# Sample attention over a resident cache in one piece instead of four rounds, in a two-layer decoder step on 8 cores

## The chip, the cores and the metric

One Trainium2 chip runs the program on all 8 cores, cores 0 to 3 on one die and 4 to 7 on the other. Every core does a different slice of the tokens and one of the eight sample sequences. The metric is the device time of the slowest core in microseconds.

## The reference, cut to what matters

The change lies in the first layer's mixer. For the one new token of each sample sequence it computes attention over 4096 past positions, 32 pages of 128 rows that a page table finds, and over itself:

```python
def mla_sample(...):
    q_lat = jnp.einsum('bshn,chn->bshc', q_nope, w_uk)
    ckv_past = pool_ckv[layer_idx, page_table].reshape(db, -1, A_KV_LORA)
    kpe_past = pool_kpe[layer_idx, page_table].reshape(db, -1, A_ROPE)
    sc_past = (q_lat . ckv_past + q_pe . kpe_past) * SM_SCALE
    sc_self = (q_lat . ckv + q_pe . kpe) * SM_SCALE
    p = softmax(concatenate([sc_past, sc_self]))
    o_lat = p[past] @ ckv_past + p[self] @ ckv
    return einsum('bshc,chv->bshv', o_lat, w_uv)
```

Beside it stand causal attention of 8 heads over the 512 prompt tokens, and the HGRN2 branch (a gated linear recurrence of 4 heads, in chunks). The three results go through one output projection. SwiGLU blocks lie before and behind; all is float32.

## The kernel before, in words

A core goes through: the first SwiGLU block (0 to about 380 us, weights by other buffers), the mixer of layer 0 (to about 642 us), and then three SwiGLU blocks and a convolution (to the end). From the mixer on, weights come as 131 **units** of up to 128x2048 f32 (1 MB), in the order of `T_UNITS`. A unit is loaded by SyncE's queue (`unit_load`, L619) into one of the raw slots, rounded to a high part by ScalarE (`unit_hi`, L606, into a slot of `HI_SLOT`), split into a low part in place by VectorE (`unit_lo`, L612), and used by TensorE in three products (L644 to L646), which free the slot. Units 0 to 11 are the mixer's input projections (ckv and k_pe, cq, f, i, q, g, two units each), 12 to 15 its output projection (`ab_out`), and the rest the weights behind it. Up to unit 15 only 5 raw slots exist (`MID_RAW`), from unit 16 on 14 (`ALL_RAW`), because the other nine lie over tiles of the mixer. SyncE issues the loads in one order, and a wait ahead of one load holds all behind it. `LAST_READ` says for each of the nine what must be done before its first load.

The cache pages are gathered by GpSimd (indirect DMA, 128x640 f32, 320 KB each, L771), into `PAGE_SLOT`: 29 places, of which 16 lie in the five raw slots. These 16 can be loaded once unit 11 (the last of g) is used, and units 12 and later can't be loaded until the pages there have been read. The last three pages take the places of the first three.

The **head loop** (TensorE from L1990 on, with copies on ScalarE from L998 and VectorE from L1459) has 10 steps. It interleaves by hand, in the same order on each engine:

- prompt attention, one head a step: scores (`s_mm`, L2001), mask, maximum and negated maximum on VectorE (L1464 to L1468), exponential on ScalarE (L1002), scaling on VectorE (L1490, L1492), four transposes on TensorE (L2014), a copy on ScalarE (L1008), values (`o_mm`, L1995);
- sample attention in 4 **rounds** of 8 pages (steps 0 to 4): scores of a round (`ss_mm`, L2042), maximum (L1485, L1487), exponential (L1019), two transposes (L2006), copy (L1473), values (`sv_mm`, L2029), copy into `o_all` (L1014), and then in `sample_steps` the weights that join four rounds and the token itself (`top_*`, `sum_step`, `sel_w`), with `latent_mm` (L1986) in step 9;
- HGRN2 in `hgrn_step`: per head a product (`kv_mm`, L1941, L1942) and six state updates on VectorE (L1430) in steps 2 to 5; in step 6 `g_turned` (L1946) and `ot_mm` (L1950, L1953), 52 small products; `o_summed` (L1959) in step 8; at the loop's end `o_gated` (L1507) and the rounding into `mix_hi` and `mix_lo` (L1039, L1509).

In step 6 ScalarE and VectorE also split units 12 and 13. Behind the loop TensorE multiplies units 12 and 13 (they need `mix_lo` of HGRN2), then the sample's values (`sample_mm`, L2062), then units 14 and 15, and layer norm and unit 16 follow. SyncE's queue waits for the third round's `sv_mm` before unit 12's load.

Ahead of the loop, behind the values of the prompt's keys (`values_mm`, L1874), TensorE does the recurrence's past state (`state_mm`, L1882), sums of logs by chunk (`chunk_mm`, L1886 to L1891), the sample query in latent form (`lat_mm`, L1899, w_uk), and the token's own key and score (L1905 to L1913).

Of the kernel before, what the change touches and what calls it, by code (L numbers as in the profile page):

```python
# [170 lines left out]
RAW_SLOT = [n % MID_RAW if n < N_MID else _later[(n - N_MID) % ALL_RAW] for n in range(N_T)]  # L171
# [4 lines left out]
HI_SLOT += [(1, 0, 2, 3)[n % 4] for n in range(N_T - N_MID)]  # L176
# [8 lines left out]
SK = 3  # L185
# [3 lines left out]
EACH = 2  # L189
ROUND = EACH * GROUPS  # L190
ROUNDS = PAGES // ROUND
PAGE_W = SK * P + KV_LORA
PAGE_SLOT = [0, 1, 2, 3, 4, *range(5, 21), 21, 22, 23, 24, 25, 26, 27, 28, 0, 1, 2]
RAW_PAGES = range(5, 21)
PAGE_QUARTER = ROUND // 2
assert len(PAGE_SLOT) == PAGES
# [3 lines left out]
for _name, _width in (("ident", P), ("ones", P), ("later", P), ("same", P), ("upto", 68), ("after", 68), ("pairs", 68), ("causal", 66),  # L200
# [10 lines left out]
        ("keys_mm", HEADS // 2), ("q_turned", 2), ("values_mm", BLOCKS), ("state_mm", 1), ("chunk_mm", 3), ("lat_mm", 1), ("own_turned", 1),  # L211
# [5 lines left out]
        ("ke_t_kept", 1), ("g_t_kept", 1), ("s_weighed", 1), ("o_squared", 1), ("o_log", 1), ("o_factor", 1)),  # L217
# [3 lines left out]
        ("v_kept", BLOCKS), ("q_s_ready", 1 + SK), ("own_k_ready", 1), ("qk_ready", 2), ("kd_ready", 1), ("self_max", 1), ("qe_t_kept", 1),  # L221
# [11 lines left out]
def build(nc, dram):  # L233
    ctx = ExitStack()
    with ctx:
# [55 lines left out]
        def R(n):  # L291
# [55 lines left out]
        pg22, pg28 = tiles_at(at_x + 5 * LAT * 4, at_x + 5 * LAT * 4 + 6144, *[(f"pg{i}", [P, PAGE_W]) for i in (22, 28)])
        pg_raw = tiles_at(raw_at[0], raw_at[0] + MID_RAW * U_B, *[(f"pg{i}", [P, PAGE_W]) for i in RAW_PAGES])
        pg = [pg0, pg1, pg2, pg3, pg4, *pg_raw, pg21, pg22, pg23, pg24, pg25, pg26, pg27, pg28]
        k_t, v_t, q_t, prob0, prob1, prob_t, s_prob = tiles_at(  # L350
            R(0), R(16), ("k_t", [NOPE + ROPE + 1, HEADS, SEQ]), ("v_t", [P, BLOCKS, HEADS * VDIM]), ("q_t", [NOPE + ROPE + 1, HEADS, W]),
            ("prob0", [WP, SEQ]), ("prob1", [WP, SEQ]), ("prob_t", [P, BLOCKS, WP]), ("s_prob", [P, EACH * P]))
# [23 lines left out]
        s_max, s_neg, s_sum, s_weight = (small[:, at:at + ROUNDS + 1] for at in (18, 27, 36, 45))  # L376
# [276 lines left out]
        def block_units(no, j):  # L653
# [7 lines left out]
        HI_AHEAD, LO_AHEAD = 4, 3  # L661

# [7 lines left out]
        LAST_READ = {5: (("sv_mm", ROUNDS), ("kv_stored", 32)), 12: (("sv_mm", ROUNDS),), 9: (("sv_mm", ROUNDS),), 6: (("kv_mm", BH), ("top_spread", 1)),  # L670
                     10: (("ot_mm", 1),), 11: (("ot_mm", 1),), 13: (("latent_mm", 1), ("mix_lo_done", 1)), 7: (("latent_mm", 1),), 8: (("sample_mm", 1),)}
# [4 lines left out]
        def _(sp):  # L676
# [45 lines left out]
            for n in range(MID_RAW, N_T):  # L722
                if n == TU0["ab_out"]:
# [12 lines left out]
                    sp.wait_ge(*step("sv_mm", 3))  # L736
# [12 lines left out]
        def _(pool):  # L749
            pool.memset(small[:], 1.0).then_inc(S("small_set"), 1)  # L750
            pool.wait_ge(*step("small_set", 1))
            pool.memset(s_max[:, ROUNDS:ROUNDS + 1], NEG).then_inc(S("s_max_set"), 1)
# [17 lines left out]
            def page(k):  # L770
                pool.indirect_dma_start(pg[PAGE_SLOT[k]][:], None, dram["cache"], bass.IndirectOffsetOnAxis(ap=page_row[:, k:k + 1], axis=0)) \  # L771
                    .then_inc(S(f"pages_in{k // PAGE_QUARTER}"), 16)

            for k in range(3):
                page(k)
# [5 lines left out]
            for k in (3, 4):  # L781
                page(k)

            pool.wait_ge(*step("unit_used", TU0["g"] + 2))
            for k in range(5, 21):
                page(k)

            pool.wait_ge(*step("values_mm", BLOCKS))
            page(21)
            page(22)  # L790

            pool.wait_ge(*step("lat_mm", 1))
            for k in (23, 24, 25):
                page(k)

            pool.wait_ge(*step("kv_stored", 32))
            pool.wait_ge(*step("self_mm", 1))
            for k in (26, 27):
                page(k)

            pool.wait_ge(*step("qk_turned", 1))
            page(28)

            pool.wait_ge(*step("sv_mm", 1))
            for k in (29, 30, 31):
                page(k)
# [5 lines left out]
            for k in range(2 * ROUNDS):  # L812
                pool.wait_ge(*step(f"pages_in{k}", 16 * PAGE_QUARTER))
# [11 lines left out]
        def _(act):  # L825
# [169 lines left out]
            act.activation(o_all[0:CG, ROUNDS, :], bank[5][0:CG, 256:512], ACT.Copy).then_inc(S("self_kept"), 1)  # L995

            for t in range(HEADS + 2):
# [142 lines left out]
        def _(dve):  # L1140
# [318 lines left out]
            for t in range(HEADS + 2):  # L1459
# [885 lines left out]
```

## Time and profile before

| | us |
|---|---|
| three runs | 1008.36, 1025.67, 1004.65; median 1008.36 |
| the profiled execution, slowest core | 1008.08 |
| its span on core 7, first to last instruction | 1006.5 |
| spans of cores 0 to 3 | 985.6 to 987.5 |
| spans of cores 4 to 7 | 1001.3 to 1006.5 |

The profiled execution's own time is 1.6 us above its span and within 0.3 us of the median. Engines: PE is TensorE, PEld its weight load, DVE VectorE, ACT ScalarE, POOL GpSimd, SP SyncE's queue. All times are from the start of the span of core 7 unless another core is named. PEclk is the granted TensorE clock, 1.00 for 2.4 GHz and 0.50 for 1.2 GHz; values between are means over a stretch.

### The profile page before, as it was taken

What the parts mean: (1) busy time and instruction counts of PE and PEld (TensorE: products, weight loads), DVE (VectorE), ACT (ScalarE), POOL (GpSimd) and SP (SyncE); (2) the same over time, 40 slices, a digit from 0 to 9 for tenths busy, and PEclk for the clock granted to TensorE, in tenths of its full rate; (3) what the DMA queues carried; (4) which work ended last, traced back from release to release, by engine and by line L of the source; (5) the groups of instructions that cost most, each with busy time, mean ns of one, the idle gap of its engine ahead of it and who ended that gap; (6) DMA issues with size and microseconds to landing.
All of it is one profiled execution on the core that took longest, in us unless ns stands there. A gap on an engine that the chain in (4) does not pass through costs nothing.

```text
span 1006.5 us, 16015 instructions; the slowest of 8 cores (985.6 to 1006.5 us)
## 1 busy us (share of the span) xinstructions
PE 923.0 (92%) x5753; PEld 736.3 (73%) x5753; DVE 688.8 (68%) x816; ACT 512.7 (51%) x610; POOL 43.9 (4%) x51
## 2 busy tenths in 40 slices
PE   5999999999999998989978888899999999989892
PEld 4999999999999998766665466466656655556551
DVE  4879984369997654654414453588879888978781
ACT  5755542135554433622601132677787767766761
POOL 0000000000000003001423000000000000000000
PEclk9999999999999998999966766799999999989997
DMA  7513323513331816511453296699999999999940
GB/s 217 147 43 106 103 83 93 164 43 105 105 124 36 248 41 193 176 45 69 104 182 118 82 316 210 226 315 342 339 327 336 339 338 325 334 343 332 331 171 11
DMA packets 34972, 190.28 MB, mean 189 GB/s; under 512 B 4526, under 2 KB 4568, under 8 KB 18319
## 3 DMA queue, kind: packets, MB, share of 16 engines
q1 hardware_dynamic: 31632, 175.15, 53.2%
q0 software_dynamic: 3264, 14.12, 4.5%
q8 instruction: 47, 0.77, 0.3%
q14 instruction: 29, 0.24, 0.1%
HBM read 187.91 MB, written 0.89 MB: 188 GB/s over the span
## 4 chain that ended last, share of the span: by engine, by line
PE 77%; DVE 6%; issue 5%; DMA 5%; ACT 3%; SPq 2%; another core or an unknown queue 1%; DVEq 0%; ACTq 0%
PE banks L644 12%; PE banks L646 11%; PE banks L645 11%; PE banks L1689 6%; PE banks L1691 6%; PE banks L1690 6%; PE banks L479 5%; PE banks L481 5%; PE banks L480 5%; DMA sb_t_raw<-in_w_t 3%; DVE sb_t_lo L612 2%; SPq L619 1%; PE banks L2042 1%; DMA sb_x<-in_x 1%; PE banks L1953 1%
## 5 line engine op out<-in xcount | busy, mean ns | idle before, releaser
L612 DVE TENSOR_TENSOR sb_t_lo<-sb_t_raw,sb_t_hi 128x2048 fp32r<-128x2048 f32 (+2 forms) x131 | 293.3, 2262 | 50.8 <-ACT sb_t_hi L606 50.5
L606 ACT ACTIVATE sb_t_hi<-sb_t_raw 128x2048 fp32r<-128x2048 f32 (+2 forms) x131 | 247.1, 1897 | 106.0 <-PE banks L646 86.0
L644 PE MATMUL banks<-sb_t_hi,sb_x_hi 128*67 128x512 f32 (+1 forms) x336 | 129.6, 386 | 9.7 <-DVE sb_x_lo L1541 8.2
L645 PE MATMUL banks<-sb_t_lo,sb_x_hi 128*67 128x512 f32 (+1 forms) x336 | 128.6, 383 | 0.0
L646 PE MATMUL banks<-sb_t_hi,sb_x_lo 128*67 128x512 f32 (+1 forms) x336 | 128.6, 383 | 0.0
L481 PE MATMUL banks<-sb_a_hi,sb_w_lo 128*128 128x258 f32 x352 | 99.8, 283 | 0.0
L479 PE MATMUL banks<-sb_a_hi,sb_w_hi 128*128 128x258 f32 x352 | 99.5, 283 | 0.2 <-DVE sb_a_lo L1193 0.2
L480 PE MATMUL banks<-sb_a_lo,sb_w_hi 128*128 128x258 f32 x352 | 99.4, 282 | 0.0
L1689 PE MATMUL banks<-sb_sum_hi,sb_w_hi 128*128 128x258 f32 x288 | 82.1, 285 | 3.8 <-DVE sb_gate L1209 2.2
L1690 PE MATMUL banks<-sb_sum_lo,sb_w_hi 128*128 128x258 f32 x288 | 81.5, 283 | 0.0
L1691 PE MATMUL banks<-sb_sum_hi,sb_w_lo 128*128 128x258 f32 x288 | 81.4, 283 | 0.0
L644 PEld LDWEIGHTS banks<-sb_t_hi,sb_x_hi 128*67 128x67 f32 x336 | 47.0, 140 | 38.1 <-issue 13.7
L395 ACT ACTIVATE sb_w_hi<-sb_raw 128x768 fp32r<-128x768 f32 (+2 forms) x40 | 33.7, 843 | 73.7 <-PE banks L481 70.0
L646 PEld LDWEIGHTS banks<-sb_t_hi,sb_x_lo 128*67 128x67 f32 x336 | 46.8, 139 | 27.9 <-issue 1.8
L479 PEld LDWEIGHTS banks<-sb_a_hi,sb_w_hi 128*128 128x128 f32 x352 | 66.6, 189 | 0.4 <-issue 0.4
L481 PEld LDWEIGHTS banks<-sb_a_hi,sb_w_lo 128*128 128x128 f32 x352 | 66.5, 189 | 0.0
L480 PEld LDWEIGHTS banks<-sb_a_lo,sb_w_hi 128*128 128x128 f32 x352 | 66.4, 189 | 0.0
L401 DVE TENSOR_TENSOR sb_w_lo<-sb_raw,sb_w_hi 128x768 fp32r<-128x768 f32 (+2 forms) x40 | 38.2, 956 | 40.9 <-ACT sb_w_hi L395 38.6
L645 PEld LDWEIGHTS banks<-sb_t_lo,sb_x_hi 128*67 128x67 f32 x336 | 47.1, 140 | 25.8 <-issue 1.4
L644 PE MATMUL banks<-sb_t_hi,sb_h_hi 128*128 128x512 f32 (+4 forms) x144 | 55.2, 383 | 9.7 <-DVE sb_t_lo L612 6.2
L1689 PE MATMUL banks<-sb_b_hi,sb_w_hi 128*128 128x258 f32 x216 | 61.4, 284 | 0.0
L1690 PE MATMUL banks<-sb_b_lo,sb_w_hi 128*128 128x258 f32 x216 | 61.0, 282 | 0.0
(351 smaller groups left out, 1930.5 us busy)
## 6 DMA issues: line engine op xcount, KB each, us to landing
sb_t_raw<-in_w_t SPq DMA_DIRECT2D x127, 1024.0 KB, 17.4
sb_w_raw<-in_w_group SPq DMA_DIRECT2D x36, 512.0 KB, 4.0
sb_raw<-in_w SPq DMA_DIRECT2D x16, 384.0 KB, 4.1
sb_raw<-in_w SPq DMA_DIRECT2D x16, 320.0 KB, 5.2
sb_raw<-in_w SPq DMA_DIRECT2D x8, 512.0 KB, 5.3
sb_x<-in_x SPq DMA_DIRECT2D x4, 516.0 KB, 10.1
sb_t_raw<-in_w_t SPq DMA_DIRECT2D x2, 768.0 KB, 7.7
sb_t_raw<-in_w_t SPq DMA_DIRECT2D x2, 576.0 KB, 7.1
```

Of the source, the lines that this page charges most:

```text
L401: nc.vector.tensor_tensor(w_lo[slot][:, 0:w, :], raw[slot][:, 0:w, :], w_hi[slot][:, 0:w, :], ALU.subtract).then_inc(S("w_lo_done"), 1)
L479: nc.tensor.matmul(out, wh, xh, start=first and t == 0, stop=False)
L480: nc.tensor.matmul(out, wh, xl, start=False, stop=False)
L481: mm = nc.tensor.matmul(out, wl, xh, start=False, stop=last and t == len(chunks) - 1)
L606: nc.scalar.activation(t_hi[HI_SLOT[n]][:, 0:chunks * width], t_raw[RAW_SLOT[n]][:, 0:chunks * width], ACT.Copy).then_inc(S("unit_hi"), 1)
L612: nc.vector.tensor_tensor(t_lo[RAW_SLOT[n]][:, 0:chunks * width], t_raw[RAW_SLOT[n]][:, 0:chunks * width], t_hi[HI_SLOT[n]][:, 0:chunks * ...
L644: nc.tensor.matmul(out, token_hi(k), wh, start=first and i == 0, stop=False)
L645: nc.tensor.matmul(out, token_hi(k), wl, start=False, stop=False)
L646: mm = nc.tensor.matmul(out, token_lo(k), wh, start=False, stop=last and i == len(parts) - 1)
L1689: mm(to, wh, xh, start=start and i == 0, stop=False, skip_group_check=not start)
L1690: mm(to, wh, xl, start=False, stop=False, skip_group_check=not start)
L1691: last = mm(to, wl, xh, start=False, stop=i == KC // 2 - 1, skip_group_check=not start)
```

## The change

**Sample attention.** All 32 pages have a place of their own. Scores of 8 pages are made in each of steps 0 to 3, into two PSUM banks (4 and 5); in step 4 there is one maximum and one exponential over 1024 columns, in step 5 eight transposes (four, then the row maxima, then four), copied half by VectorE and half by ScalarE, and in step 6 the values of all 32 pages, one `sv_mm`. `o_all` has 2 parts instead of 5, so `latent_mm` has 4 products instead of 10. `s_prob` and its transpose lie in the first 128 columns of 16 page places, where the keys stood.

**Places.** Units 0 and 1 go to raw slots 3 and 4; units 2 to 11 go round slots 0 to 2 alone. Six pages are gathered into slots 3 and 4 once two units are used, and 10 instead of 16 behind unit 11. Three places more come from w_uk's, z_f's and z_q's memory behind `kd_ready`. `LAST_READ` waits for `sv_mm`, and so does unit 12's load. The first units behind the mixer take other high slots, free after `ot_mm`.

**Head loop.** It has 11 steps: a head's transposes come two steps behind its scores and its values three. `ot_mm` is in step 7. Units 12 and 13 are split behind `o_gated`. `lat_mm` goes ahead of `chunk_mm` and `state_mm`.

```diff
-RAW_SLOT = [n % MID_RAW if n < N_MID else _later[(n - N_MID) % ALL_RAW] for n in range(N_T)]
+RAW_SLOT = [3, 4, 0, 1, 2, 0, 1, 2, 0, 1, 2, 0, 2, 3, 4, 0] + [_later[(n - N_MID) % ALL_RAW] for n in range(N_T - N_MID)]
...
-HI_SLOT += [(1, 0, 2, 3)[n % 4] for n in range(N_T - N_MID)]
+HI_SLOT += [(2, 3, 1, 0)[n % 4] for n in range(N_T - N_MID)]
...
             elif n >= N_MID:
-                nc.scalar.wait_ge(*step("unit_used", N_MID))
+                nc.scalar.wait_ge(*step("ot_mm", 1))
                 nc.scalar.wait_ge(*step("state_stored", 32))
...
+        STEPS, KV_STEP, SX_TOP, SX_TURN = HEADS + 3, 2, 4, 5
+        scores, top_bank = banks[:, 4:6, :].rearrange("p b n -> p (b n)"), bank[5]
...
-                    sp.wait_ge(*step("sv_mm", 3))
+                    sp.wait_ge(*step("sv_mm", 1))
...
+            load_pages("a", 3)
+            pool.wait_ge(*step("unit_used", N_EARLY))
+            load_pages("raw", len(EARLY_PAGES))
...
             pool.wait_ge(*step("unit_used", TU0["g"] + 2))
-            for k in range(5, 21):
-                page(k)
+            load_pages("raw", 10)
...
+                if t == SX_TOP:
+                    act.wait_ge(*step("sx_max", 1))
+                    act.activation(s_prob, scores.rearrange("p (i n) -> p i n", n=P), ACT.Exp, bias=s_neg[:, 0:1], scale=SM_SCALE,
+                                   accum_out=s_sum[:, 0:1]).then_inc(S("sx_exp"), 1)
...
-                    highs(N_MID - 2)
...
+                if t == HEADS + 1:
+                    highs(N_MID - 2)
...
-                if t == 6:
-                    lows(N_MID - 2)
...
                     dve.tensor_tensor(out, fac, g_t[:].rearrange("p h t -> p (h t)"), ALU.mult).then_inc(S("o_gated"), 1)
+                    lows(N_MID - 2)
...
+            def sample_steps(t):
+
+                if t < EACH // 2:
+                    scored(2 * t)
+                    scored(2 * t + 1)
...
+                if t == SX_TURN + 1:
+                    wait("spt_kept_act", 1)
+                    mm(top_bank[:, P:P + 1], top_row[0:1, :], ones[0:1, 0:1], start=True, stop=True).then_inc(S("top_spread"), 1)
+                    wait("spt_kept", 1)
+                    for i in range(EACH):
+                        for j in range(GROUPS):
+                            done = mm(bank[4][j * CG:(j + 1) * CG, 0:KV_LORA], s_prob_t[:, i, j * CG:(j + 1) * CG], pg[GROUPS * i + j][:, SK * P:],
+                                      start=i == 0, stop=i == EACH - 1)
+                    done.then_inc(S("sv_mm"), 1)
```

The order on TensorE in step 2 of the head loop, before: the first head's values, scores, the transposes of a round, a head's transposes, the recurrence's product, a round's values, and the next round's scores.

```order
L1995 MATMUL banks<-sb_prob_t,sb_v_t 64x66 [waits pt_kept]
L2001 MATMUL banks<-sb_k_t,sb_q_t 66x512 [waits p_exp]
L2006 MATMUL banks<-sb_cst,sb_s_prob 128x128 [waits sx_exp]
L2014 MATMUL banks<-sb_cst,sb_prob_199 128x66 [waits p_scaled,pt_kept]
L1941 MATMUL banks<-sb_vsp_152,sb_kd 128x512 [waits vector_steps,v_spread]
L2029 MATMUL banks<-sb_pg_182,sb_s_prob_t 32x256 [waits spt_kept,so_kept]
L2042 MATMUL banks<-sb_pg_190,sb_q_s 32x128 [waits spt_kept,pages_in4]
```

The order on TensorE in steps 4 and 5, now: L2017 are scores, L2023 values, L2032 transposes of a head, L1936 and L1937 the recurrence, L1976 and L1981 the transposes of the row maxima and of the probabilities.

```order
L2017 MATMUL banks<-sb_k_t,sb_q_t 66x512 [waits p_exp]
L2023 MATMUL banks<-sb_prob_t,sb_v_t 64x66 [waits pt_kept]
L2032 MATMUL banks<-sb_cst,sb_prob_186 128x66 [waits p_scaled,pt_kept]
L1936 MATMUL banks<-sb_vsp_153,sb_kd 128x512 [waits vector_steps,v_spread]
L1937 MATMUL banks<-sb_vsp_153,sb_kd 128x256
L1976 MATMUL banks<-sb_cst,sb_small 1x128 [waits vector_sample_steps,sx_exp]
L1981 MATMUL banks<-sb_cst,sb_pg_raw 128x128 x4
L1981 MATMUL banks<-sb_cst,sb_pg_raw 128x128 [waits vector_sample_steps]
L1981 MATMUL banks<-sb_cst,sb_pg_raw 128x128 x3
L2017 MATMUL banks<-sb_k_t,sb_q_t 66x512 [waits p_exp]
```

A head's scores, values and transposes now stand first in a step, and no wait on a round's exponential or copy stands between scores of pages.

The order on VectorE at the end of the head loop, before: L1504 and L1507 make `o_gated`, L1509 `mix_lo` of HGRN2, L1511 copies the latent, L1513 is `mix_lo` of the prompt's heads, L612 the splits of units 14 and 15.

```order
L1456 TENSOR_TENSOR sb_sel_w<-sb_cst,sb_small 128x40 [waits vector_sample_steps]
L1504 SCALAR_TENSOR_TENSOR sb_o_fac<-banks,sb_cst,sb_o_fac 128x268 [waits scalar_steps]
L1507 TENSOR_TENSOR sb_o_b<-sb_o_fac,sb_g_t 128x268 [waits vector_steps,scalar_steps]
L1509 TENSOR_TENSOR sb_mix_lo<-sb_o_b,sb_mix_hi 128x268 [waits mix_hi_done]
L1511 COPY sb_lat_t<-banks 128x16 [waits tensor_sample_steps]
L1513 TENSOR_TENSOR sb_mix_lo<-banks,sb_mix_hi 128x4x66 [waits mix_hi_done]
```

And now, at the same place (L1464 copies the latent, L614 is the split of units 12 and 13):

```order
L1460 TENSOR_TENSOR sb_sel_w<-sb_cst,sb_small 128x16 [waits vector_sample_steps]
L1464 COPY sb_lat_t<-banks 128x16 [waits tensor_sample_steps]
L1502 SCALAR_TENSOR_TENSOR sb_o_fac<-banks,sb_cst,sb_o_fac 128x268 [waits scalar_steps]
L1505 TENSOR_TENSOR sb_o_b<-sb_o_fac,sb_g_t 128x268 [waits vector_steps,scalar_steps]
L614 TENSOR_TENSOR sb_t_lo_101<-sb_t_raw_87,sb_t_hi_114 128x2048 [waits unit_hi]
L614 TENSOR_TENSOR sb_t_lo_102<-sb_t_raw_88,sb_t_hi_113 128x2048 [waits unit_hi]
L1508 TENSOR_TENSOR sb_mix_lo<-sb_o_b,sb_mix_hi 128x268 [waits mix_hi_done]
```

The latent's copy has moved ahead of `o_gated`, and two unit splits have moved between `o_gated` and `mix_lo`.

## Rows read from the trace of the kernel before

**Rows 1.** Windows of core 7: stretch, length, busy us of PE, PEld, DVE, ACT, POOL; clock, DMA share, GB/s.
```profile
640.00:650.00 10.00, 7.79 (x23) 4.38 (x24) 7.55 (x8) 8.49 (x8) 0.00 (x0) 0.66 0.39 123
650.00:960.00 310.00, 298.57 (x1418) 184.86 (x1417) 265.33 (x181) 225.47 (x168) 2.17 (x5) 0.99 1.00 333
960.00:970.00 10.00, 9.82 (x45) 5.70 (x44) 7.90 (x5) 7.30 (x5) 0.00 (x0) 1.00 0.75 284
```
**Rows 2.** SyncE's queue from 565 to 650 us; timeline of unit 16's first product.
```profile
569.98 77.98 SPq L619 DMA_DIRECT2D sb_t_raw<-in_w_t  x19
...
642.21 0.66 PE L644 MATMUL banks<-sb_t_hi,sb_x_hi 128*67 128x512 f32 x1 [3.18 <-DVE sb_x_lo L1541]
```
**Rows 3.** Windows of core 7: the head loop in parts, what follows to unit 16, the whole loop.
```profile
531.20:590.40 59.20, 48.08 (x375) 29.50 (x375) 26.55 (x78) 10.12 (x30) 7.23 (x8) 0.73 0.46 142
590.40:603.40 13.00, 12.93 (x62) 12.95 (x62) 6.10 (x8) 5.23 (x7) 1.34 (x2) 0.50 0.91 344
617.70:642.20 24.50, 19.46 (x89) 13.09 (x90) 10.28 (x13) 8.25 (x11) 0.00 (x0) 0.78 0.83 281
531.20:617.70 86.50, 73.02 (x496) 51.97 (x496) 36.56 (x98) 18.68 (x46) 8.56 (x9) 0.66 0.52 174
```
**Rows 4.** Groups of TensorE and VectorE in the head loop: count, busy us, mean ns, idle before.
```profile
L2001 PE MATMUL banks<-sb_k_t,sb_q_t 97*66 97x512 f32 x16 | 11.3, 793 | 1.0 <-DVE sb_small L1407 1.0
L1485 DVE TENSOR_REDUCE sb_small<-banks 128x1 f32<-128x256 f32 x4 | 1.7, 425 | 23.3 <-PE banks L2042 17.0 <-remote 6.3
L1440 DVE TENSOR_REDUCE sb_top_row<-banks 1x32 f32<-1x128 f32 x4 | 0.9, 270 | 0.0
```
**Rows 5.** Chain of waits of core 7, the end of the head loop: start, us, what.
```profile
604.57 1.92 PE banks L2001 x2
...
610.31 0.63 PE banks L2014 x4
610.95 0.32 PE banks L1979 x2
611.27 1.10 PE banks L1959 x2
612.37 1.07 PE banks L1995 x8
613.45 4.37 PE banks L1986 x20
```
**Rows 6.** Timeline: unit splits and `o_gated` on ScalarE and VectorE.
```profile
593.65 3.69 ACT L606 ACTIVATE sb_t_hi<-sb_t_raw 128x2048 fp32r<-128x2048 f32 x2
595.65 4.49 DVE L612 TENSOR_TENSOR sb_t_lo<-sb_t_raw,sb_t_hi 128x2048 fp32r<-128x2048 f32 x2 [2.29 <-ACT sb_t_hi L606]
...
614.25 0.44 DVE L1507 TENSOR_TENSOR sb_o_b<-sb_o_fac,sb_g_t 128x268 f32<-128x268 f32 x1 [0.17 <-DVE sb_o_fac L1504]
```
**Rows 7.** Timeline: a unit's load and split, and unit 11's split and first product.
```profile
437.17 0.33 SPq L619 DMA_DIRECT2D sb_t_raw<-in_w_t  x1
...
442.29 1.93 ACT L606 ACTIVATE sb_t_hi<-sb_t_raw 128x2048 fp32r<-128x2048 f32 x1
...
481.36 1.92 ACT L606 ACTIVATE sb_t_hi<-sb_t_raw 128x2048 fp32r<-128x2048 f32 x1 [0.88 <-PE banks L646]
...
485.82 0.42 PE L644 MATMUL banks<-sb_t_hi,sb_h_hi 128*67 128x512 f32 x1 [1.76 <-DVE sb_t_lo L612]
```
**Rows 8.** Chain of waits of core 7 ahead of the head loop.
```profile
507.92 1.90 issue
...
528.22 0.51 PE banks L1905 x3
...
531.25 1.94 PE banks L2001 x2
```
**Rows 9.** Windows of core 7 ahead of the head loop.
```profile
499.00:531.20 32.20, 24.40 (x134) 20.65 (x131) 6.33 (x16) 3.92 (x8) 12.29 (x13) 0.69 0.57 179
```
**Rows 10.** Windows of core 2 ahead of its head loop, which begins at 518.6 us.
```profile
499.00:518.50 19.50, 17.64 (x122) 14.89 (x120) 5.68 (x14) 2.73 (x6) 11.18 (x12) 0.82 0.85 263
```

More of the change, by code:

```diff
@@ L188 @@
 GROUPS = P // CG
-EACH = 2
-ROUND = EACH * GROUPS
-ROUNDS = PAGES // ROUND
+EACH = PAGES // GROUPS
 PAGE_W = SK * P + KV_LORA
[L193 to L196, printed above, removed]
+RAW_PAGES = 16
+EARLY_PAGES = range(10, 16)
+PAGE_SLOT = [("a", 0), ("a", 1), ("a", 2), *(("raw", i) for i in EARLY_PAGES), ("t", 0), ("t", 1), *(("raw", i) for i in range(10)),
+             ("o", 0), ("o", 1), ("kt", 0), ("uk", 0), ("uk", 1), ("uk", 2), ("uk", 3), ("uk", 4), ("kv", 0), ("kv", 1), ("q", 0)]
+PAGE_WAIT = 4
+assert len(set(PAGE_SLOT)) == PAGES
 _c = 0
@@ L347, in build @@
[L347 to L350, printed above, removed]
+        pg_t = tiles_at(at_t, at_t + 3 * HD * 4, *[(f"pg_t{i}", [P, PAGE_W]) for i in range(2)])
+        pg_uk = tiles_at(at_w + 17408, at_w + 17408 + HEADS * KV_LORA * 4 + 2 * HD * 4 + Q_LORA * 4, *[(f"pg_uk{i}", [P, PAGE_W]) for i in range(5)])
@@ L810, in _ @@
             pool.wait_ge(*step("v_kept_t", 4))
-            for k in range(2 * ROUNDS):
-                pool.wait_ge(*step(f"pages_in{k}", 16 * PAGE_QUARTER))
+            for k in range(PAGES // PAGE_WAIT):
+                pool.wait_ge(*step(f"pages_in{k}", 16 * PAGE_WAIT))
             for k, at in enumerate((WP - 2, WP - 1, WP + 1, W + 1)):
@@ L1875, in _ @@
                 done.then_inc(S("values_mm"), 1)
-            wait("keys_kept", 6)
-            wait("keys_decayed", BLOCKS)
-            for h in range(BH):
-                head = slice(h * DK, (h + 1) * DK)
-                for b in range(BLOCKS):
-                    done = mm(bank[1][:, head], kk[:, b, head], vv[:, b, head], start=b == 0, stop=b == BLOCKS - 1)
-            done.then_inc(S("state_mm"), 1)
+            wait("w_uk_loaded", 16)
+            wait("q_t_kept", 2)
+            wait("v_kept", 1)
+            for c in range(SK):
+                width = min(SR, KV_LORA - c * SR)
+                for h in range(HEADS):
+                    done = mm(bank[5][0:width, 256 + c * HEADS + h:256 + c * HEADS + h + 1], w_uk[:, h, c * SR:c * SR + width],
+                              q_t[0:NOPE, h, WP:W], start=True, stop=True)
+            done.then_inc(S("lat_mm"), 1)
             wait("keys_kept", HEADS)
@@ L1892, in _ @@
             done.then_inc(S("chunk_mm"), 1)
-            wait("chunk_exp", 4)
-            wait("w_uk_loaded", 16)
-            for c in range(SK):
-                width = min(SR, KV_LORA - c * SR)
-                for h in range(HEADS):
-                    done = mm(bank[4][0:width, 256 + c * HEADS + h:256 + c * HEADS + h + 1], w_uk[:, h, c * SR:c * SR + width],
-                              q_t[0:NOPE, h, WP:W], start=True, stop=True)
-            done.then_inc(S("lat_mm"), 1)
-            wait("v_kept", 1)
+            wait("keys_decayed", BLOCKS)
+            for h in range(BH):
+                head = slice(h * DK, (h + 1) * DK)
+                for b in range(BLOCKS):
+                    done = mm(bank[1][:, head], kk[:, b, head], vv[:, b, head], start=b == 0, stop=b == BLOCKS - 1)
+            done.then_inc(S("state_mm"), 1)
+            wait("q_s_ready", 1 + SK)
             for c in range(SK):
@@ L1959, in hgrn_step, with scored @@
                     mm(bank[7][:, 0:BH * W], ones, o_b[:].rearrange("p h t -> p (h t)"), start=True, stop=True).then_inc(S("o_summed"), 1)
+            def scored(i):
+                for j in range(GROUPS):
+                    k = GROUPS * i + j
+                    if k % PAGE_WAIT == 0:
+                        wait(f"pages_in{k // PAGE_WAIT}", 16 * PAGE_WAIT)
+                    for c in range(SK):
+                        done = mm(scores[j * CG:(j + 1) * CG, i * P:(i + 1) * P], q_s[:, c, :], pg[k][0:SR, c * P:(c + 1) * P],
+                                  start=c == 0, stop=c == SK - 1)
+                if i == EACH - 1:
+                    done.then_inc(S("ss_mm"), 1)
@@ L2032, in _ @@
[L2032 to L2044 removed]
+                sample_steps(t)
```

291 lines of the change are left out of this document (132 added, 159 removed).

## The prediction

> **What bounds the kernel now.** I read the windows first. From 650 to 960 us the 16 DMA engines are at a share of 1.00 and 333 GB/s, and TensorE is busy 298.6 of 310 us at a clock of 0.99 [rows 1]: both are at their end there, and neither part of the code is touched by the change. A unit of 1.049 MB takes 1.049 MB / 333 GB/s = 3.15 us of transfer. From 640 to 650 us the DMA share is 0.39, so all 14 raw slots are then full; the stream waits for TensorE. The first product of unit 16 is at 642.2 [rows 2], and 1006.5 - 642.2 = 364.3 us follow. So two times decide, which I call G, the start of unit 16 (642.2), and S, the start of the stream behind the mixer (570.0, [rows 2]). As long as the stream keeps the slots full, what G gains the end gains.
>
> When does it not? Transfers stop at about 960 + 0.75 x 10 = 967.5 us [rows 1]. Unit 30 is the first that needs a slot used again by a unit behind the mixer (unit 16, free at about G + 5.7), and 18 units (12 to 29) go ahead of it, 18 x 3.15 = 56.7 us and 1.1 us for the first to begin. So the stream limits if S + 57.8 > G + 5.7, that is if G - S is under 52.1 us. Before it is 72.2.
>
> Then I read the head loop, 531.2 to 617.7, 86.5 us. TensorE is busy 73.0 of it and idle 13.5, at a mean clock of 0.66 [rows 3]. Groups show why it is idle: VectorE stood 23.3 us in front of the four round maxima (L1485) [rows 4], and TensorE waited for what came of them. The loop is thus mostly TensorE's work at a low clock, and a change of its order can win 13.5 us at the very most without a change of clock.
>
> **The change part by part.** All against the profiled execution, 1008.1 us with 1.6 outside its span; it is 0.3 us under the median of the runs.
>
> *Raw ring of three slots, ahead of the loop.* Unit 11 takes the slot of unit 8, not of unit 6. A lone load takes 5.1 us from issue to the rounding (437.17 to 442.29) [rows 7]. Unit 9's end is at about 481.3, which released unit 11's rounding; unit 8's end is 12 products of 0.235 us before, 478.5. Then 478.5 + 5.1 = 483.6, rounding 1.9, split 2.3 and two hops of 0.1 make 488.0 against 485.8: **+2.2 us**. The other units have spare time: unit 5's load waits for unit 2's end instead of unit 0's, and with 2 MB of early pages beside it lands perhaps 8 us later than it was rounded, while it is not used for another 12. That bound is 0 to +3 us; I take 0.
>
> *lat_mm first, state_mm behind.* The same instructions. VectorE's three products of qe, ke and kd now run under state_mm. From L1905 to the first scores it is 531.25 - 528.22 = 3.0 us [rows 8], of which VectorE's work was waited for; now the own key, its copies and one more ScalarE copy stay, some 2.1 us, and a wait of 0.5 for the decay's exponential is gone: **-1.4 us** (between 0 and -2).
>
> *Pages.* Six of the gathers leave the burst behind unit 11 (16 then, 10 now). All but one page are released before the loop, and the last, by the loop's first transposes, some 15 us before its scores. No wait on a page is priced.
>
> *Steps 0 to 3.* Page scores are the same products; what leaves is TensorE's wait for the round's answer. I count the whole 13.5 us of idle time as gone, **-13.5**.
>
> *Steps 4 and 5, once.* The maximum, exponential and first copy are bigger, but run beside heads. In step 5 TensorE stands: VectorE comes to the row maxima (0.9 us, [rows 4]) only behind six state updates and a head's mask and maximum; then the last four transposes. I take **+4.7 us** for this and small waits. At the least it is those 0.9 us, at the most a round's idle time as before, 23.3 / 4 = 5.8.
>
> *latent_mm.* 8 rows for 20, 4.4 us x 12/20 = **-2.6 us** [rows 5].
>
> *Splits of units 12 and 13.* They ran under the 13 us of ot_mm, 3.7 us on ScalarE and 4.5 on VectorE [rows 6], at no cost. Now they stand between o_gated and mix_lo on VectorE, and mix_lo releases unit 12's product. From the end of o_summed: TensorE's own work is the sum's spread 0.3, two heads' values 2.1, a transpose 0.6 and latent_mm 1.8, together **4.9 us** [rows 5]. VectorE first waits for latent_mm (0.3 + 1.1 + 0.6 + 1.8 = 3.8), copies it 0.3, makes o_gated 1.2, splits 4.6 and makes mix_lo 0.5: **10.4 us**. The difference, **+5.5 us**, is new idle time of TensorE. At the least it is 0 (if heads lag as much), at the most 3.7 + 4.5 = 8.2.
>
> *Behind the mixer.* Unit 16's rounding may come earlier; its split stands behind the residual as before, so G gains nothing by it.
>
> The loop with what it delays: 86.5 - 13.5 + 4.7 - 2.6 + 5.5 = 80.6 us, and G = 642.2 + 2.2 - 1.4 - 5.9 = 637.1. Now S: of the 80.6 us, ot_mm and its like (13.0), two more steps and latent_mm lie behind sv_mm: 13.0 + scores 1.9 + four values 4.3 + three transposes 1.9 + 3.2 (o_summed, spread, latent_mm) = 24.3, and the new 5.5. With the 24.5 us to unit 16 [rows 3], G - S = 54.3 us. That is 2.2 above the 52.1, so the stream doesn't limit, just. The sum is 1008.1 + 2.2 - 1.4 - 5.9 = **1003.0 us**.
>
> **The rivals.**
>
> *A. The loop at 1.2 GHz.* Its TensorE work goes mostly by the clock: L2001 took 11.3 us for 16 rows where 1.92 a pair, its half-clock time, would make 15.4 [rows 4, 5]. If denser small products leave the clock at 0.50 throughout, L2001 adds 4.1, and the other 36.8 us of the first stretch (48.1 - 11.3) between 0 and 36%, of which I take 5: +9.1. With +5.5 for the exposed splits and +2.2 for the ring nothing is then won: 1003.0 + 9.1 = **1012 us**. It decides from a mean clock under about 0.58 in the loop. For it: the stretch of ot_mm, busy 12.93 of 13.0, has 0.50 [rows 3]. Against it: steps with the most columns had most of the 0.73.
>
> *B. The loop at 2.4 GHz up to sv_mm.* L2001 gives 3.6, the other 36.8 us up to 32%, of which I take 8, as VectorE's 26.6 us of work is then near the bound: -11.6, **991 us**. For it: the idle holes go, and TensorE ran at 0.99 where it was dense with wide products [rows 1]. The Trainium skill (TensorE: Matmul & The Clock Gate, "HAM oscillation — how this bites in real kernels") says that gaps in TensorE's work drop it to the low clock and that closing them brings the high one back; by that rule this is the outcome. The stretch at 12.93 of 13.0 us busy and 0.50 [rows 3] speaks against busy time alone being enough.
>
> *C. A stall on cores 4 to 7 goes.* Core 7 has 32.2 us from 499 to the loop with TensorE busy 24.4 [rows 9], core 2 has 19.5 with 17.6 [rows 10], for the same work; between 505 and 513 us the chain has only "issue" between state products [rows 8]. The page burst runs then. Fewer pages in it and another order may end the stall: up to 32.2 - 19.5 - (some 3 of clock) = 9.7, **993 us**. Against it: core 2 has the same burst. In the sum it stays as it is.
>
> *D. The stream limits.* If TensorE's tail behind sv_mm gets shorter than I reckon, G - S falls below 52.1 and each further us is lost at the end; or sv_mm comes late for a page. It takes back up to 4 us of a gain: **1004 to 1007 us**, no change.
>
> **How the numbers follow.** Forecast 0.50 (its own range 998 to 1008), A 0.20, B 0.10, C 0.12, D 0.08. A change of 2% either way (988.2 and 1028.5) is about what a measurement of this kernel can tell. Faster than that needs B and C together, 981 us, or B and some of C: 0.06. Slower needs A with every upper end, 1012 + 3 + 2.7 + 1.1 = 1019, and 10 us more that I don't see: 0.03. The range takes B and C's ends in part and A's: 990 to 1014.
>
> **What would show it.** Right: a loop of about 80 us on core 7 with no row of VectorE waiting 6 us for page scores; one wait of 3 to 5 us in step 5; TensorE idle about 5 us ahead of unit 12's product, with L614 between L1505 and L1508; unit 11's product some 2 us later; G - S between 52 and 55; a stream without a gap from S on, and 364 us from G to the end. Wrong: idle time that comes back in steps 0 to 3 (a page, or VectorE's state updates), a clock in the loop far from 0.66, or a DMA share under 1.00 between S and G.

## The result, and the profile after

The changed kernel takes 1015.78 us (median of 4 runs, 1012.83 to 1017.18); beside it the kernel before took 1013.38 (4 runs, 1004.65 to 1025.67). The ratio is 1.0096, with an interval of 1.0071 to 1.0122: slower by one per cent. Executions in which one die was disturbed are left out of every ratio here.

I forecast 1003.0 and a range to 1014. The head loop became much faster than I said, and the end came later all the same. The two dies, 17 us apart before (986.5 and 1003.5 us), are now alike. Cores of the profiled execution after (1017.18 us):

```profile
core 5: 1015.6 us, clock 0.938
...
core 7: 1011.2 us, clock 0.940
die 0 (median of its cores): 1010.9 us, clock 0.939
die 1 (median of its cores): 1011.3 us, clock 0.939
```

The rows below are core 7's, as those of before are; core 5 ends 4 us later with the same picture.

Timeline of core 7 after: SyncE's queue between 540 and 600 us, and between 576 and 615 us.

```profile
571.04 3.26 SPq L621 DMA_DIRECT2D sb_t_raw<-in_w_t  x4
...
612.11 3.13 SPq L621 DMA_DIRECT2D sb_t_raw<-in_w_t  x2
```

Four loads (units 12 to 15), and then none for 38 us. The queue's waits from 500 to 700 us (line waited at, releaser, total, times, longest):

```profile
SPq L741 <- PE banks L1989: 46.3, 1, 46.3
SPq L619 <- PE banks L648: 40.2, 2, 37.8
```

L741 is the wait for `sv_mm`, and L619 the wait in `unit_load` for the slot's last user: 37.8 us for a product of TensorE. Before, the longest wait for a slot's last user (there L617) was 9.5 us:

```profile
SPq L617 <- PE banks L646: 67.3, 23, 9.5
```

Windows of core 7 after, columns as in [rows 1]:

```profile
580.00:590.00 10.00, 9.09 (x53) 8.38 (x52) 2.27 (x7) 5.14 (x7) 0.00 (x0) 0.50 0.55 220
590.00:600.00 10.00, 5.66 (x14) 3.13 (x15) 4.43 (x4) 1.35 (x4) 0.00 (x0) 0.50 0.01 2
600.00:610.00 10.00, 8.51 (x50) 6.40 (x49) 4.82 (x4) 3.96 (x4) 0.00 (x0) 0.84 0.00 0
...
640.00:650.00 10.00, 9.32 (x44) 5.64 (x45) 7.97 (x5) 6.69 (x5) 0.00 (x0) 1.00 1.00 345
650.00:960.00 310.00, 284.50 (x1309) 173.58 (x1308) 248.54 (x170) 211.39 (x158) 2.17 (x5) 0.96 1.00 341
960.00:970.00 10.00, 10.00 (x54) 6.67 (x52) 7.97 (x6) 6.89 (x7) 0.00 (x0) 1.00 0.95 338
```

From 590 to 610 nothing moves. From 640 on the share is 1.00 without the pause of before, and TensorE is busy 284.5 us of 310 where it was 298.6 [rows 1]: it now waits for units. Groups of the page (busy, mean ns, idle before) say the same of ScalarE:

```profile
L608 ACT ACTIVATE sb_t_hi<-sb_t_raw 128x2048 fp32r<-128x2048 f32 (+2 forms) x131 | 247.9, 1898 | 162.6 <-DMA sb_t_raw<-in_w_t 130.5
```

The loads' order shows which slot it is. SyncE's loads in the changed program, units 12 to 19 in order (`sb_t_raw_85` is slot 0, `_89` slot 4):

```
L621 DMA sb_t_raw_87<-in_w_t 128x2048 [waits sv_mm,unit_used]
L621 DMA sb_t_raw_88<-in_w_t 128x2048 [waits unit_used]
L621 DMA sb_t_raw_89<-in_w_t 128x2048 [waits unit_used]
L621 DMA sb_t_raw_85<-in_w_t 128x2048 [waits unit_used]
L621 DMA sb_t_raw_89<-in_w_t 128x2048 [waits unit_used]
L621 DMA sb_t_raw_85<-in_w_t 128x2048 [waits unit_used]
L621 DMA sb_t_raw_86<-in_w_t 128x2048 [waits unit_used]
L621 DMA sb_t_raw_90<-in_w_t 128x2048 [waits sv_mm,kv_stored]
```

Unit 16 takes slot 4, which unit 14 holds, and unit 17 slot 0 of unit 15. The diff has it: the new list is put together from two parts, its second part counts n from 0, but the index is still `(n - N_MID) % ALL_RAW`. For n = 0 that is -16 mod 14 = 12, and `_later[12]` is 4.

Timeline of TensorE on core 7 after: unit 11's and unit 12's first products, and unit 16's (G).

```profile
489.03 0.66 PE L646 MATMUL banks<-sb_t_hi,sb_h_hi 128*67 128x512 f32 x1 [4.28 <-DVE sb_t_lo L614]
...
526.89 1.04 PE L2017 MATMUL banks<-sb_k_t,sb_q_t 97*66 97x512 f32 x2 [0.61 <-DVE sb_small L1405]
...
553.45 1.10 PE L1936 MATMUL banks<-sb_vsp,sb_kd 67*128 67x512 f32 x2 [0.79 <-DVE sb_state L1428]
556.14 0.37 PE L1976 MATMUL banks<-sb_cst,sb_small 128*1 128x128 f32 x1 [1.16 <-ACT sb_pg_raw L1015]
559.91 1.09 PE L1981 MATMUL banks<-sb_cst,sb_pg_raw 128*128 128x128 f32 x4 [2.55 <-DVE sb_top_row L1442]
...
594.34 0.66 PE L646 MATMUL banks<-sb_t_hi,sb_mix_hi 128*67 128x512 f32 x1 [5.25 <-DVE sb_mix_lo L1508]
...
622.97 0.67 PE L646 MATMUL banks<-sb_t_hi,sb_x_hi 128*67 128x512 f32 x1 [6.76 <-DVE sb_x_lo L1538]
```

The loop and its exposed splits take 526.89 to 594.34, 67.4 us in the place of 86.5, at a mean clock of 0.74 in the place of 0.66 [rows 3]. Windows up to S, of the whole, and behind S:

```profile
526.90:571.00 44.10, 39.60 (x366) 25.23 (x367) 25.75 (x72) 9.09 (x25) 3.63 (x5) 0.81 0.11 35
526.90:594.30 67.40, 57.69 (x483) 41.75 (x483) 34.84 (x91) 17.07 (x38) 3.63 (x5) 0.74 0.25 86
571.00:594.30 23.30, 18.09 (x118) 16.52 (x116) 9.09 (x19) 7.99 (x14) 0.00 (x0) 0.62 0.52 181
```

G is 622.97 in the place of 642.21 [rows 2]. From G to the end it is 1011.2 - 623.0 = 388.2 us in the place of 364.3.

### The profile page after: what moved, and what is told of

It is laid out like the page before. It is cut to its first block, busy times and chain, and to the rows that moved or that the text cites. A ratio compares the mean times of both kernels' runs of the same rounds, so it can differ in the third digit from the quotient of the medians.

```text
span 1015.6 us, 15949 instructions; the slowest of 8 cores (1008.6 to 1015.6 us)
## 1 busy us (share of the span) xinstructions
PE 916.3 (90%) x5741; PEld 725.4 (71%) x5741; DVE 688.6 (68%) x807; ACT 512.0 (50%) x602; POOL 44.6 (4%) x51
## 4 chain that ended last, share of the span: by engine, by line
PE 64%; DMA 12%; SPq 9%; DVE 6%; issue 5%; ACT 3%; DVEq 0%; ACTq 0%
DMA sb_t_raw<-in_w_t 11%; SPq L621 9%; PE banks L646 8%; PE banks L647 7%; PE banks L648 7%; PE banks L1686 6%; PE banks L1688 6%; PE banks L1687 5%; PE banks L481 5%; PE banks L483 5%; PE banks L482 5%; DVE sb_t_lo L614 2%; ACT sb_t_hi L608 1%; PE banks L1962 1%; DMA sb_x<-in_x 1%
## 5 line engine op out<-in xcount | busy, mean ns | idle before, releaser
L614 DVE TENSOR_TENSOR sb_t_lo<-sb_t_raw,sb_t_hi 128x2048 fp32r<-128x2048 f32 (+2 forms) x131 | 295.0, 2264 | 99.0 <-ACT sb_t_hi L608 98.5
L646 PE MATMUL banks<-sb_t_hi,sb_x_hi 128*67 128x512 f32 (+1 forms) x336 | 131.8, 392 | 21.4 <-DVE sb_x_lo L1538 12.2
```

Source lines behind the costliest of these rows:

```text
L614: nc.vector.tensor_tensor(t_lo[RAW_SLOT[n]][:, 0:chunks * width], t_raw[RAW_SLOT[n]][:, 0:chunks * width], t_hi[HI_SLOT[n]][:, 0:chunks * ...
L646: nc.tensor.matmul(out, token_hi(k), wh, start=first and i == 0, stop=False)
```

## The experiments

All kernels with "mended ring" have the changed kernel's mixer and a table counted rightly. The table at the end of this section has the times that decide.

**The ring alone, both ways.**

```diff
-RAW_SLOT = [...] + [_later[(n - N_MID) % ALL_RAW] for n in range(N_T - N_MID)]
+RAW_SLOT = [...] + [_later[n % ALL_RAW] for n in range(N_T - N_MID)]
```

> The kernel after with the ring of 14 slots counted from unit 16, so that unit 16 takes slot 1, 17 slot 5 and so on, and slots 4 and 0 come last, as in the kernel before. Theory T (the stream behind the mixer stops at unit 16, because the table gives it slot 4, which unit 14 still holds): the load of unit 16 follows unit 15's without a stop, from S = 573.3 on, unit 16's first product comes at about 621.6 (625.9 less the 4.3 us that its late load adds), G - S is 48.3, under my bound of 52.1, so the stream sets the end: 573.3 + 57.8 - 5.7 + 364.3 = 989.7 us of span, 991 us. Rival P (the time is lost ahead of the loop, where unit 11's gap put the loop's start 5.6 us later, and the stop is only where slots would be full anyway): 1013 to 1017 us as the kernel after.

Measured 988.63 us, ratio 0.9807 (0.9751 to 0.9863). The reverse, in the kernel before:

```diff
-RAW_SLOT = [n % MID_RAW if n < N_MID else _later[(n - N_MID) % ALL_RAW] for n in range(N_T)]
+RAW_SLOT = [n % MID_RAW for n in range(N_MID)] + [_later[(n - N_MID) % ALL_RAW] for n in range(N_T - N_MID)]
```

> The kernel before with nothing but the ring of 14 slots counted as the kernel after counts it: unit 16 in slot 4, unit 17 in slot 0. Theory T: the load of unit 16 waits for unit 14's products, 18.2 us behind unit 12's first (as in the kernel after), at 617.7 + 18.2 = 635.9 us on the slowest core, and from there it is 400.7 us to the end as in the kernel after: 1036.6 us of span, 1038 us, 3% slower. Rival P (before, G - S is 72, so the slots are full long before they are needed and a stop of the stream costs nothing): 1005 to 1013 us.

Measured 1037.64 us, ratio 1.0302 (1.0257 to 1.0347). Rival P falls twice. The index costs 3% in the changed kernel, and 3% in the kernel before too, where G - S is 72 us. On core 1 of the mended ring the longest wait for a slot's last user is 8.5 us, and the DMA engines are busy in the stretch where those of the kernel after stood:

```profile
SPq L619 <- PE banks L648: 85.4, 30, 8.5
```

```profile
580.00:590.00 10.00, 10.00 (x55) 9.50 (x55) 0.57 (x3) 1.70 (x4) 0.00 (x0) 0.50 1.01 301
590.00:600.00 10.00, 4.76 (x22) 3.58 (x21) 6.13 (x7) 4.58 (x5) 0.00 (x0) 0.50 1.00 329
600.00:610.00 10.00, 9.12 (x52) 6.74 (x50) 4.53 (x3) 4.56 (x5) 0.00 (x0) 0.84 1.01 342
```

**Which of S and G sets the end.** The stream later, with `ot_mm` as one more wait of SyncE ahead of unit 12:

```diff
                     sp.wait_ge(*step("sv_mm", 1))
+                    sp.wait_ge(*step("ot_mm", 1))
```

> The kernel with the mended ring, and the load of unit 12 waiting for ot_mm as well as for sv_mm, so that the whole stream starts 10.9 us later (S = 584.2 in the place of 573.3) while units 12 and 13 are still there when ScalarE comes to round them (589.2). If the stream sets the end (G - S under 52.1): the whole 10.9 us come out at the end, 1002 us. If G sets it: nothing, or what unit 12's later landing costs G, 0 to 3 us over the mended ring.

Measured 998.08 us, ratio 0.9918 (0.9890 to 0.9946): 9.5 us over the mended ring, for 10.3 us more between the loop's start and S. G came only 4.7 us later (621.9 in the place of 617.2, medians of the cores), so it can't have given the 9.5. And G earlier, with units 12 and 13 rounded ahead of `o_squared` and split ahead of the sum's spread:

```diff
+                    highs(N_MID - 2)
                     act.wait_ge(*step("ot_mm", 1))
...
-                if t == HEADS + 1:
-                    highs(N_MID - 2)
...
+                    lows(N_MID - 2)
                     dve.wait_ge(*step("sum_spread", 1))
...
-                    lows(N_MID - 2)
```

> The kernel with the mended ring, and units 12 and 13 rounded on ScalarE ahead of o_squared and split on VectorE ahead of the sum's spread, in idle time. TensorE's 5.25 us ahead of unit 12's product go to about 0.8, and G comes some 4.4 us earlier. If the stream sets the end: the same time as the mended ring, within 1 us, as S does not move. If G sets it: 4.4 us less than the mended ring.

Measured 987.17 us, ratio 0.9802 (0.9759 to 0.9845): 1.5 us less than the mended ring, inside both intervals, though TensorE's wait ahead of unit 12 fell from 5.25 to 1.56 us (core 3):

```profile
591.45 0.66 PE L646 MATMUL banks<-sb_t_hi,sb_mix_hi 128*67 128x512 f32 x1 [1.56 <-DVE sb_mix_lo L1507]
```

So the stream sets the end once G - S is some 49 us or less, as it is with the mended ring.

**Idle time and the clock.** The page scores wait in steps 0 to 3:

```diff
                 if t < EACH // 2:
+                    if t < KV_STEP:
+                        wait("p_exp", t + 1)
+                    else:
+                        wait("state_step", (NCH + 1) * (t - KV_STEP + 1))
                     scored(2 * t)
```

> The kernel with the mended ring, and the same page scores with a wait ahead of them in steps 0 to 3: for the exponential of the step's own head (steps 0 and 1, about 1.8 us of idle TensorE each) and for the step's state updates (steps 2 and 3, about 3 us each), so that the rounds' idle time comes back in part, some 9.6 us, with no work added. If idle time costs only itself: sv_mm and S come at most 9.6 us later from the loop's start on (44.2 us in the mended ring becomes at most 54), the clock in steps 0 to 3 stays at 1.00, and the time is 998 us or less. If the idle time also takes the clock (my rival B, read the other way): the granted clock of steps 0 to 3 falls to 0.5 to 0.8, the page scores of a step take up to 5 us in the place of 2.5, S comes 16 to 22 us later, and the time is 1004 to 1010 us.

Measured 1009.05 us, ratio 1.0030 (1.0002 to 1.0058). The four waits on core 1:

```profile
532.73 1.69 PE L1962 MATMUL banks<-sb_pg_a,sb_q_s 96*32 96x128 f32 x14 [1.61 <-ACT sb_prob L1003]
541.63 0.82 PE L1962 MATMUL banks<-sb_pg_raw,sb_q_s 96*32 96x128 f32 x3 [1.60 <-ACT sb_prob L1003]
551.42 2.06 PE L1962 MATMUL banks<-sb_pg_raw,sb_q_s 96*32 96x128 f32 x26 [3.07 <-DVE sb_state L1428]
564.81 2.55 PE L1962 MATMUL banks<-sb_pg_uk,sb_q_s 96*32 96x128 f32 x26 [3.12 <-DVE sb_state L1428]
```

They are 9.4 us in sum, and S comes 19.5 us later from the loop's start. Windows of steps 0 to 3, with the waits:

```profile
528.30:568.00 39.70, 30.30 (x231) 19.78 (x234) 14.20 (x36) 3.94 (x11) 2.03 (x3) 0.59 0.08 26
```

and with the mended ring alone:

```profile
531.50:554.00 22.50, 22.47 (x258) 15.81 (x259) 15.62 (x41) 4.39 (x12) 2.08 (x3) 1.00 0.16 46
```

The clock falls from 1.00 to 0.59 and takes as much again as the idle time, the second case of the expectation. Idle time is not all that goes with a low clock: from 580 to 590 us TensorE of core 1 is busy 10.00 of 10 us at 0.50 with the mended ring (the first of its rows above), in and behind the small products of `ot_mm`.

**What lies ahead of the loop.** The old ring of five, and all 16 raw pages behind unit 11:

```diff
-RAW_SLOT = [3, 4, 0, 1, 2, 0, 1, 2, 0, 1, 2, 0, 2, 3, 4, 0] + ...
+RAW_SLOT = [n % MID_RAW for n in range(N_MID)] + ...
...
-            pool.wait_ge(*step("unit_used", N_EARLY))
-            load_pages("raw", len(EARLY_PAGES))
...
-            load_pages("raw", 10)
+            load_pages("raw", 16)
```

> The kernel with the mended ring of 14, and in the stretch ahead of it the old ring of five slots, with no early pages: all 16 pages of the raw slots are gathered behind unit 11. Unit 11's product comes at 485.8 in the place of 489.0, without the 4.3 us of idle TensorE and at the high clock, so the values begin 5.6 us earlier. If the number of gathers in the burst made the stall on cores 4 to 7 of the kernel before (my rival C): state_mm's stretch grows by up to 10 us on some cores, and the slowest core gains nothing, 988 to 993 us. If the order of lat_mm and state_mm ended it, or it had another cause: the loop starts at about 519 us on all cores and the time is 983 us.

Measured 993.26 us, ratio 0.9877 (0.9850 to 0.9904). The stall is back, on cores 0 to 3 in this execution. Windows of 505 to 510 us, core 1:

```profile
505.00:510.00 5.00, 0.00 (x0) 0.00 (x0) 0.43 (x1) 0.00 (x0) 3.80 (x5) 0.79 1.02 396
```

and core 4, which has the same program:

```profile
505.00:510.00 5.00, 5.00 (x48) 4.50 (x48) 1.06 (x5) 0.00 (x0) 3.78 (x5) 0.77 0.97 302
```

The groups of TensorE on core 1 name the wait; what it waited for, VectorE's copies, was itself late, behind 6.18 us of its own that the trace puts to "remote":

```profile
L1878 PE MATMUL banks<-sb_q_t,sb_w_uk 64*96 64x1 f32 x32 | 5.2, 295 | 9.6 <-DVE sb_v_t L1382 9.6
```

Cores 4 to 7 gained as forecast (spans of 975 to 978), but the slowest core counts. With the early splits on top (label old_ring_early_splits) it was 992.59 us, ratio 0.9875 (0.9844 to 0.9906), the same.

> Mended ring of 14, old ring of five ahead of it, and the splits of units 12 and 13 in idle time ahead of o_gated. S and G both come 5.6 us earlier, and G 4 us more. Where the stream sets the end (S to the end is 411 us in all of the runs so far) this gives the same as the old ring alone, 983 us; where G sets it, 979 us; with the stall back on some cores, 988 to 992 us.

The old order of `state_mm` and `lat_mm`, with the mended ring:

```diff
-("lat_mm", 1), ("chunk_mm", 3), ("state_mm", 1)
+("state_mm", 1), ("chunk_mm", 3), ("lat_mm", 1)
```

> The kernel with the mended ring, and state_mm and lat_mm back in their old order (state products first, the 48 small products of lat_mm behind the chunk's). If my term of -1.4 us for the order is right: the loop starts 1.4 us later and the time is 990 us. If the order ended the stall of cores 4 to 7: some cores start the loop up to 10 us later, 995 to 998 us. If the order costs clock instead (48 products of one column right ahead of the loop): the loop starts earlier on the undisturbed cores and the time is under 988 us.

Measured 989.55 us, ratio 0.9841 (0.9817 to 0.9865), and all cores begin the loop between 523.3 and 529.0 us, so it was not the order that ended the stall. The time can't be told from the mended ring's, but the loop up to S took 47.5 us in the place of 44.1.

**How much of a burst.** Four raw slots ahead of the loop and 13 gathers behind unit 11:

```diff
+RAW_SLOT = [4, 0, 1, 2, 3, 0, 1, 2, 3, 0, 1, 2, 2, 3, 4, 0] + ...
...
+EARLY_PAGES = range(13, 16)
```

> The kernel with the mended ring of 14, with four raw slots in the place of three ahead of the loop (only slot 4 takes early pages, three of them behind unit 0; unit 11 takes the slot of unit 7), and so 13 gathers behind unit 11 where the mended ring has 10 and the kernel before 16. Unit 11 comes at 485.8 with no gap ahead of it, and the values 5.6 us earlier. If the stall of the burst grows step by step with the gathers: half of what the old ring brought back, the slowest core at 984 to 989 us. If 13 gathers stall nothing that 10 don't: 983 us. If the stall is there with its full length from 13 on: 992 us, as with the old ring.

The profiled execution took 991.45 us; there is no ratio for this kernel. Its cores 0 to 3 have spans of 974.0 to 977.5 and cores 4 to 7 981.6 to 989.9, with waits ahead of `lat_mm` of 4.7 to 5.3 us on three of these four and 1.1 on the other: about half a stall, the first case. Then unit 12 in slot 11, with the early splits, on three slots and ten gathers:

```diff
+_ring = [11, 2, 3, 4, 0, 1, 5, 12, 9, 6, 10, 13, 7, 8]
+RAW_SLOT = [3, 4, 0, 1, 2, 0, 1, 2, 0, 1, 2, 0] + [_ring[n % ALL_RAW] for n in range(N_T - N_MID + 4)]
```

> The kernel with the mended ring, unit 12 in slot 11 (free at the last state update, some 12 us ahead of sv_mm) and the later units one slot on, and the splits of units 12 and 13 in idle time as in the run of the early splits. One unit of 3.1 us of transfer lies ahead of sv_mm, and G comes 4 us earlier. If both bounds hold as read so far (S of the stream plus 411 us, less the one unit: 408 from sv_mm's end; G plus 363 us): 3 us less than the mended ring, 985.5 us. If the time has another bound than these two: the same as the mended ring within 1 us.

The first time the ratio was 0.9843 (0.9742 to 0.9945); repeated as early_unit12_again, 986.32 us, ratio 0.9804 (0.9756 to 0.9853). It isn't to be told from the mended ring: whether the head start is worth 2 or 3 us stays open. All together, with four slots:

> Four raw slots ahead of the loop, unit 12 in slot 11, and the early splits, all with the mended ring. If 13 gathers cause no new stall: 5.6 and 3 us under the mended ring, 980 us. With half a stall: 983 to 986 us. With the full stall of the old ring: 989 us.

Measured 987.85 us, ratio 0.9831 (0.9811 to 0.9850), between the second case and the third. The waits ahead of `lat_mm` are 3.2 to 5.2 us on cores 4 to 7, half a stall again. Last, its 13 gathers cut in two, 6 and 7:

```diff
-            load_pages("raw", 13)
+            load_pages("raw", 6)
             pool.wait_ge(*step("values_mm", BLOCKS))
+            load_pages("raw", 7)
```

> The combined kernel (four raw slots ahead of the loop, unit 12 in slot 11, early splits), with the 13 gathers behind unit 11 cut in two: six at once, and seven behind the last value product. The number of gathers and all their bytes stay. If the stall comes from the length of the burst in one piece: no core waits 5 us ahead of lat_mm, the slowest core's loop starts at 520 to 523 us in the place of 530, and the time is 977 to 980 us. If it comes from the number of pages gathered ahead of the loop, however spaced: the stall stays, 986 to 988 us. If the seven late gathers land too late for the scores of step 1 or 2: TensorE waits for pages at 525 to 535 us, and 982 to 990 us.

Measured 991.82 us, ratio 0.9826 (0.9776 to 0.9876), over all three cases and not to be told from the run before it. Cores 4 to 7 still begin the loop at 529.2 to 532.9 us, cores 0 to 3 at 520.5 to 522.5. The stall only moved to where the gathers now are: VectorE on core 7,

```profile
517.66 0.69 DVE L1396 SCALAR_TENSOR_TENSOR sb_qe<-sb_z_q,sb_qe 67x512 f32<-67x512 f32 x1 [4.06 <-issue]
```

The deciding times, each the median of the eight cores of the profiled execution, in us, worked out from the same rows as above:

| kernel | loop to S | G - S | G to end | S to end |
|---|---|---|---|---|
| before | 34.5 | 73.3 | 363.9 | 436.7 |
| after | 44.2 | 52.6 | 387.0 | 439.6 |
| before, shifted ring | 34.4 | 77.3 | 387.2 | 464.8 |
| mended ring | 44.1 | 48.4 | 363.0 | 411.8 |
| late stream | 54.4 | 39.3 | 372.8 | 412.1 |
| early splits | 44.2 | 44.6 | 365.1 | 410.1 |
| gaps | 63.6 | 49.4 | 360.9 | 410.4 |
| old order | 47.5 | 49.6 | 361.1 | 410.7 |

Where the stream doesn't stop, S to the end is never under 410 us in this table and G to the end never under 361. These are not hard floors: with the old ring single cores have 407 and 359.6. The stopped stream fits too: on core 7 after, 1011.2 - 612.1 = 399.1 us, and four units of 1.049 MB / 341 GB/s = 3.08 us each had gone ahead, 411.4 together.

## Why the prediction was wrong, by its own steps

- **"Unit 30 is the first that needs a slot used again ... and 18 units go ahead of it."** This step failed. It is true of the table before; I carried it over to the new one without working out the new list, and "the stream doesn't limit, just" and "364.3 us from G to the end" hang on it. Four units go ahead, and the fifth waits for unit 14. It measured 3% in both kernels that differ by it alone. The sign to look for was mine (a share under 1.00 between S and G); the cause was in the diff's first line.
- **The structure G against S was right, its bound a little high.** 52.1 us was worked out with the 333 GB/s of before [rows 1]. In the kernel after the stream moves 341 over the same stretch, and the two least times of the table give 410 - 361 = 49.
- **The loop, 80.6 us: mis-sized, 67.4.** The idle time of the rounds went as said, the waits around steps 4 and 5 were 0.79, 1.16 and 2.55 = 4.5 us (said 4.7), `latent_mm` 1.8 us (said 4.4 - 2.6), the exposed splits 5.25 (said 5.5). What I held fixed was the clock: it was 0.74, not 0.66. That is rival B in part, which I gave 0.10. Up to `sv_mm` the loop took 44.1 us (clock 0.81, not the 1.00 of B) where my sum has 80.6 - 29.8 = 50.8, and behind it 23.3 where my sum has 24.3 + 5.5 = 29.8. The Trainium skill (TensorE: Matmul & The Clock Gate, "HAM oscillation — how this bites in real kernels") says that gaps drop the clock and closing them restores it. The runs agree in direction: the clock was 1.00 without and 0.59 with gaps of 1.6 to 3.1 us. These gaps are shorter than those that the section names, and 580 to 590 us with the mended ring has 0.50 without a gap; there the measured rows decide.
- **The raw ring, +2.2: mis-sized, +5.6.** Unit 11 came 3.2 us later (489.03 against 485.82 [rows 7]), and behind the 4.28 us of idle time its twelve products ran at the low clock, 5.2 us to the next product in the place of 2.8. The same mechanism again.
- **The order of `lat_mm`, -1.4.** Between 0 and -2 was the bound; on core 2, which had no stall, the values to the loop take 22.0 us in the place of 21.1. With the mended ring they take 22.8 us in the new order and 22.7 in the old (medians of the cores). It gains nothing there, but with the new order the loop begins at the high clock on seven of eight cores (two score products in 1.04 us where 1.94 stood [rows 8]), with the old one on none, and it is 3.4 us faster up to S.
- **Rival C came** (0.12, priced 9.7 us): from the values to the loop core 7 takes 21.9 us where it took 32.1, and cores 0 to 3 and 4 to 7 now agree. The stall goes with the length of the burst: with 16 gathers the longest wait ahead of `lat_mm` was 9.6 us, with 13 it was 5.3, with 10 at most 1.2. (With 10, unit 11 came later too; from 16 to 13 it did not.) It is on one die only, which the count of gathers doesn't explain.
- **Rival D** had the right limit, but I priced it at up to 4 us, from S and G alone. G - S was to be 54.3; with the mended ring it is 48.4, so the stream sets the end even there. B and C together were to give 981 us; with the table mended they gave 988.6, which is 14 us under my forecast.
- The forecast was thus off on both sides: some 14 us better at G than said, and 24 us worse behind it. The stopped stream took part at G as well: unit 12 to unit 16 took 28.6 us in the place of 24.5, which is 25.1 again with the mended ring (median).

## What to carry to other kernels

Write out a changed table of slots, or read the order of the loads, before judging what a stream does: name the user of each slot again. Where a deep ring of weights feeds a long tail, follow two times, the start of the stream and the start of its first user, since each has its own least time to the end (here some 410 and 361 us), and an edit pays only on the side that limits. And price idle time of TensorE in a stretch of small products above its own length: here 9.4 us of waits made S 19.5 us later.

## What the runs showed that I had not expected

- With 13 or 16 gathers of 320 KB back to back, TensorE and VectorE of the cores of one die stand still for up to 9.6 us, while the cores of the other die run the same program without it. In that time the DMA share is 1.02 at 396 GB/s on core 1, and 0.97 at 302 on core 4 of the other die. In each set of runs it is the die whose cores are the long ones in the kernel before as well: 0 to 3 with the old ring, 4 to 7 with four slots. Cutting the burst in two moved the stall and did not end it. What the engines wait for is not shown by the trace ("issue", "remote") and stays open; a smaller number of pages ahead of the loop is what helped.
- Waits of 1.6 us in each of two steps and 3.1 us in the next two were enough for a mean clock of 0.59 over 39.7 us.
- No version beat the mended ring by more than the intervals: 0.9807, and 0.9802 to 0.9804 with early splits and unit 12's head start.
